# Latent queries in six weight tiles instead of eight, rotary rows on GpSimd and ScalarE, and two means moved

**Trace summary.** The page is one execution under the profiler, slowest core; times in us unless marked ns, Lnnn a source line. Parts: engine busy times, 40 slices in busy tenths (PEclk is TensorE's granted clock), DMA queues, the critical chain, the costliest instruction groups (busy, mean ns, idle before and its releaser), DMA issues.

```text
span 1101.8 us, 13776 instructions
## 1 busy us (share of the span) xinstructions
PE 1091.3 (99%) x5148; PEld 882.0 (80%) x5148; DVE 557.4 (51%) x790; ACT 426.1 (39%) x679; POOL 104.0 (9%) x126
## 2 busy tenths in 40 slices
PE   9999999999999999999999999999999999999998
PEld 7787788888888888888878765788888888888887
DVE  6787967444344333242476589656334433453321
ACT  5756445333223222131456558545223322322110
POOL 6000000010001000000102023000001100100000
DMA  7513233333332323232233200233333233327431
GB/s 230 168 58 91 64 115 96 96 95 95 95 95 95 98 98 99 101 100 83 72 93 101 83 17 2 77 119 92 102 98 101 80 114 95 95 77 175 112 126 46
DMA packets 103241, 106.00 MB, mean 96 GB/s; under 512 B 26267, under 2 KB 79968, under 8 KB 103200
## 3 DMA queue, kind: packets, MB, share of 16 engines
q1 hardware_dynamic: 85488, 103.04, 30.2%
q10 hardware_dynamic: 16656, 2.10, 1.1%
q0 software_dynamic: 1056, 0.30, 0.1%
HBM read 101.23 MB, written 2.10 MB: 94 GB/s over the span
## 4 chain that ended last, share of the span: by engine, by line
PE 47%; DVE 2%; ACT 1%; issue 0%; ACTq 0%
PE ps L1766 15%; PE ps L1767 14%; PE ps L1768 14%; PE ps L2260 1%; PE ps L2232 1%; ACT o_p L1118 0%; PE ps L2246 0%; DVE tiny L1667 0%; DVE o_k L1595 0%; PE ps L2173 0%; PE ps L1818 0%; PE ps L1799 0%; PE ps L1811 0%; DVE o_p L1695 0%; PE ps L2103 0%
## 5 line engine op out<-in xcount | busy, mean ns | idle before, releaser
L1186 DVE TENSOR_TENSOR w_lo<-raw,w_hi 128x1024 fp32r<-128x1024 f32 (+2 forms) x192 | 224.6, 1175 | 397.6 <-ACT w_hi L727 396.0
L727 ACT ACTIVATE w_hi<-raw 128x1024 fp32r<-128x1024 f32 (+2 forms) x192 | 194.3, 1016 | 446.7 <-PE ps L1768 417.0
L1766 PE MATMUL ps<-h_hi,w_hi 128*128 128x512 f32 x912 | 357.6, 392 | 0.0
L1767 PE MATMUL ps<-h_lo,w_hi 128*128 128x512 f32 x912 | 355.1, 389 | 0.0
L1768 PE MATMUL ps<-h_hi,w_lo 128*128 128x512 f32 x912 | 355.1, 389 | 0.0
L1766 PEld LDWEIGHTS ps<-h_hi,w_hi 128*128 128x128 f32 x912 | 171.2, 188 | 39.5 <-issue 4.4
L1768 PEld LDWEIGHTS ps<-h_hi,w_lo 128*128 128x128 f32 x912 | 171.2, 188 | 36.0
L1767 PEld LDWEIGHTS ps<-h_lo,w_hi 128*128 128x128 f32 x912 | 171.2, 188 | 35.5 <-issue 0.5
L610 POOL TENSOR_TENSOR ffn_t<-ffn_t,row_scale 128x512 f32<-128x512 f32 x40 | 50.9, 1294 | 604.7 <-ACT ffn_t L941 604.7
L1767 PE MATMUL ps<-w_lo,act_hi 128*128 128x512 f32 (+1 forms) x178 | 68.8, 387 | 0.0
L1768 PE MATMUL ps<-w_hi,act_lo 128*128 128x512 f32 (+1 forms) x178 | 68.8, 387 | 0.0
(11 more groups left out here) (334 smaller groups left out, 1169.8 us busy)
## 6 DMA issues: line engine op xcount, KB each, us to landing
raw<-in_w_ffn_in SPq DMA_DIRECT2D x88, 512.0 KB, 3.5
raw<-in_w_ffn_out SPq DMA_DIRECT2D x44, 512.0 KB, 3.7
raw<-in_e_w_in SPq DMA_DIRECT2D x17, 512.0 KB, 3.8
raw<-in_o_w_in SPq DMA_DIRECT2D x8, 512.0 KB, 3.6
raw<-in_o_w_out SPq DMA_DIRECT2D x8, 512.0 KB, 3.5
raw<-in_e_w_out SPq DMA_DIRECT2D x8, 256.0 KB, 3.8
raw<-in_e_w_out SPq DMA_DIRECT2D x4, 512.0 KB, 4.1
out_tok<-x_blocks ACTq DMA_DIRECT2D x16, 128.0 KB, 2.5
```

Of the source, the lines that this page charges most:

```text
L727: ins = act.activation(dst, src, ACT.Copy)
L1186: ins = TT(dst, src, high, ALU.subtract)
L1766: MM(dst, st_hi, mv_hi, start=start, stop=False)
L1767: MM(dst, st_hi, mv_lo, start=False, stop=False)
```

**Old kernel.**

| what | before |
|---|---|
| median of 3 runs | 1103.95 us |
| profiled execution, its own time | 1103.62 us |
| span in its trace | 1101.8 us |
| TensorE matmuls busy | 1091.3 us (99%), 5148 instructions |
| VectorE busy | 557.4 us (51%) |
| ScalarE busy | 426.1 us (39%) |
| GpSimd busy | 104.0 us (9%) |
| granted TensorE clock, mean | 1.0 of full speed |

**Task.**

```python
c_u, c_v, cq, ckv, kr = jnp.split(h @ o_w_in, O_SPLITS, axis=-1)
yc = spatial_gating(jax.nn.gelu(c_u), jax.nn.gelu(c_v), o_spatial, o_spatial_bias, o_v_gain)
...
q = (rmsnorm(cq, q_a_gain) @ w_uq).reshape(b, s, 8, 64 + 32)       # w_uq: 384 x 768
q_nope = rmsnorm(q[..., :64], q_gain[:64])
q_rope = apply_rope(rmsnorm(q[..., 64:], q_gain[64:]), cos, sin)
...
q = jnp.concatenate([q_nope, q_rope], axis=-1) * (96 ** -0.5)
k = jnp.concatenate([k_nope, k_rope of all heads], axis=-1)
sc = jnp.einsum('bqhd,bkhd->bhqk', q_blk, k)
```

**Patch.** The eight heads' 64 plain channels are packed two heads to a tile (four tiles), and their 32 rotary channels four heads to a tile (two tiles): three loads of two tiles take the place of four. The third query load moves ahead of the last three loads of the gate input; the second round of sums and both spreads go between the two slices of those loads. ScalarE evicts each query tile with its gain; VectorE multiplies by the spread roots; GpSimd multiplies the rotary rows by the two tables, and ScalarE copies the turned half into place. The spatial gates start bank by bank, and the value tiles are ordered anew among sums and spreads. In the first layer the roots of the first two query tiles (`M_EQ`) go ahead of the key's squares; in the second layer the mean of `cq` is taken one weight load later. The rotation of the shared key is folded into one accumulated product.

```diff
-O_CQ, O_CKV, O_CV, O_UKV, O_OUT = 92, 96, 100, 112, 114
-O_UQ, O_CU = (104, 105, 110, 111), (106, 107, 108, 109)
-N_LOADS = 188
+FFN_IN = (26, 121)
+FFN_OUT = (70, 165)
+O_CQ, O_CKV, O_CV, O_UKV, O_OUT = 92, 96, 100, 111, 113
+O_UQ, O_CU = (104, 105, 107), (106, 108, 109, 110)
+N_LOADS = 187
...
+    def rope_row(h):
+
+        return 64 * (1 - h % 2) + 32 * (h // 2 % 2)
...
-            he, ho = 96 * 2 * j, 96 * (2 * j + 1)
-            sp.dma_start(dst[:, :, 0:96], src[:, :, he:he + 96]).then_inc(raw_landed[n % 2], 16)
-            sp.dma_start(dst[:, :, 128:160], src[:, :, ho + 64:ho + 96]).then_inc(raw_landed[n % 2], 16)
-            sp.dma_start(dst[:, :, 192:256], src[:, :, ho:ho + 64]).then_inc(raw_landed[n % 2], 16)
+            if j == 1:
+                for h in range(HEADS):
+                    c = P * (h // 4) + rope_row(h)
+                    sp.dma_start(dst[:, :, c:c + 32], src[:, :, 96 * h + 64:96 * h + 96]).then_inc(raw_landed[n % 2], 16)
+            else:
+                for i in range(4):
+                    h = 2 * j + i
+                    sp.dma_start(dst[:, :, 64 * i:64 * i + 64], src[:, :, 96 * h:96 * h + 64]).then_inc(raw_landed[n % 2], 16)
...
+        pool.memset(mean32[:, :], 0.0).then_inc(columns_set, 1)
+        pool.wait_ge(columns_set, 2)
+        for a in range(0, P, 32):
+            pool.memset(mean32[a:a + 32, a:a + 32], 1 / 32).then_inc(columns_set, 1)
...
-        uq_swap(2)
-        uq_swap(3)
+        for r in range(2):
+            pool.wait_ge(oq_scaled, 5 + r)
+            if r:
+                pool.wait_ge(oq_turned, 5)
+            pool.tensor_tensor(kr[:, r, :], q_rope[:, r, :], tables[:, TAB_TURN:TAB_TURN + S], ALU.mult).then_inc(oq_turned, 1)
+            pool.wait_ge(oq_turned, 5 * r + 1)
+            for h in range(4 * r, 4 * r + 4):
+                a = rope_row(h)
+                pool.tensor_tensor(o_q[a:a + 32, h, :], q_rope[a:a + 32, r, :], tables[a:a + 32, TAB_KEY:TAB_KEY + S], ALU.mult
+                                   ).then_inc(oq_turned, 1)
...
+        rms(M_EQ, ps[:, 6, :], 1)
+        rms(M_EQ + 1, ps[:, 7, :], 1)
...
-        rms(M_EQ, ps[:, 6, :], 1)
-        rms(M_EQ + 1, ps[:, 7, :], 1)
...
-        def q_squares(j, b0):
+        def q_tiles(j, b0):
 
             act.wait_ge(load_used, O_UQ[j] + 1)
             for i in range(2):
-                h = 2 * j + i
-                if h >= 4:
+                t = 2 * j + i
+                if t >= 4:
                     act.wait_ge(sums_ready, M_OQ + 1)
-                elif h >= 2:
+                elif t >= 2:
                     act.wait_ge(spatial_turned, 2)
-                act.activation(q_sq(h), ps[:, b0 + i, :], ACT.Square).then_inc(oq_squared, 1)
+                act.activation(q_sq(t), ps[:, b0 + i, :], ACT.Square).then_inc(oq_squared, 1)
+            for i in range(2):
+                dst = q_rope[:, i, :] if j == 1 else q_nope[:, j + i, :]
+                act.activation(dst, ps[:, b0 + i, :], ACT.Copy, scale=g_col(G_OQR if j == 1 else G_OQN)).then_inc(oq_gained, 1)
+
+        def q_place(r):
+
+            act.wait_ge(oq_turned, 5 * r + 1)
+            for h in range(4 * r, 4 * r + 4):
+                a = rope_row(h)
+                b = a - 32 if h // 2 % 2 else a + 32
+                act.activation(o_q[b:b + 32, h, :], kr[a:a + 32, r, :], ACT.Copy).then_inc(oq_placed, 1)
...
+        q_tiles(2, 6)
         through(107)
+        rms(M_OQ + 1, ps[:, 5, :], 1)
+        through(108)
         gelu_table()
         through(109)
+        q_place(0)
         for j in range(4):
             act.wait_ge(u_scaled, j + 1)
             act.activation(u_c[:, j, :], u_c[:, j, :], ACT.Gelu_apprx_tanh).then_inc(u_ready, 1)
-        q_squares(2, 4)
-        through(110)
+        act.wait_ge(u_ready, 1)
         rms_table()
-        q_squares(3, 6)
         yc_square(0)
+        key_squares(0)
         yc_square(1)
-        key_squares(0)
-        rms(M_OQ + 1, ps[:, 3, :], 1)
+        q_place(1)
         yc_square(2)
         yc_square(3)
+        act.wait_ge(oq_turned, 10)
         key_squares(1)
...
+        e_norm(M_EQ, 6, e_q[:, 0, :], G_EQ)
+        e_norm(M_EQ + 1, 7, e_q[:, 1, :], G_EQ)
...
-        e_norm(M_EQ, 6, e_q[:, 0, :], G_EQ)
-        e_norm(M_EQ + 1, 7, e_q[:, 1, :], G_EQ)
...
-        def q_tiles(j, b0):
-
-            for i in range(2):
-                h = 2 * j + i
-                dve.wait_ge(oq_squared, h + 1)
-                tab = TAB_ODD if h % 2 else TAB_EVEN
-                STT(out=o_q[:, h, :], in0=ps[:, b0 + i, :], scalar=g_col(G_OQO if h % 2 else G_OQE),
-                    in1=tables[:, tab:tab + S], op0=ALU.mult, op1=ALU.mult).then_inc(oq_turned, 1)
-
-        def q_scale(r, banks):
+        def q_scale(r):
 
             dve.wait_ge(rs_spread, r + 1)
             dve.sem_inc(rs_used, 1)
-            for g, b in enumerate(banks):
-                h = 4 * r + g
-                TT(o_q[:, h, :], ps[:, b, :], o_q[:, h, :], ALU.mult).then_inc(oq_scaled, 1)
+            dve.wait_ge(oq_gained, 6 if r else 4)
+            for h in range(4 * r, 4 * r + 4):
+                a = 64 * (h % 2)
+                TT(o_q[a:a + 64, h, :], ps[a:a + 64, 4 + h // 2 % 2, :], q_nope[a:a + 64, h // 2, :], ALU.mult
+                   ).then_inc(oq_scaled, 1)
+            if r == 0:
+                for i in range(2):
+                    TT(q_rope[:, i, :], ps[:, 6 + i, :], q_rope[:, i, :], ALU.mult).then_inc(oq_scaled, 1)
...
+        rms(M_OQ + 1, ps[:, 5, :], 1)
         through(108)
+        q_scale(0)
+        q_scale(1)
         dve.wait_ge(load_used, O_CU[3] + 1)
+        dve.wait_ge(oq_scaled, 10)
         for j in range(4):
             TT(u_c[:, j, :], ps[:, j, :], row_scale[:, :], ALU.mult).then_inc(u_scaled, 1)
-        through(109)
-        q_tiles(2, 4)
-        through(110)
         dve.wait_ge(biases_loaded, 48)
-        dve.wait_ge(gates_mixed, 1)
         for j in range(4):
+            dve.wait_ge(gates_mixed, j + 1)
             STT(out=yc[:, j, :].rearrange("p (n i) -> p n i", n=QT), in0=ps[:, j, :].rearrange("p (n i) -> p n i", n=QT),
                 scalar=g_col(G_V + j), in1=gate_bias[:, j:j + 1, :].broadcast_to([P, QT, P]),
                 op0=ALU.mult, op1=ALU.add).then_inc(gates_ready, 1)
         yc_gate(0)
         yc_gate(1)
-        q_tiles(3, 6)
+        through(109)
+        key_gains_0()
         yc_gate(2)
         yc_gate(3)
-        key_gains_0()
-        rms(M_OQ + 1, ps[:, 3, :], 1)
         yc_sum(1)
         yc_sum(2)
-        q_scale(1, (0, 1, 2, 3))
         rms(M_OK, ps[:, 4, :], 1)
         yc_sum(3)
...
-        def spread(m, banks):
+        def spread(m, banks, ropes=0):
 
             pe.wait_ge(rs_ready, m + 1)
             for g, b in enumerate(banks):
-                ins = MM(ps[:, b, :], sel[32 * g:32 * g + 32, :], rs_of(m)[32 * g:32 * g + 32, :], start=True, stop=True)
+                w = sel32 if g >= len(banks) - ropes else sel
+                ins = MM(ps[:, b, :], w[32 * g:32 * g + 32, :], rs_of(m)[32 * g:32 * g + 32, :], start=True, stop=True)
             ins.then_inc(rs_spread, 1)
...
-            if j == 1:
+            if j == 2:
                 cq_mean()
...
-        def q_sums(r, bank):
-
-            pe.wait_ge(oq_turned, 4 * r + 4)
-            sums4(bank, [(mean_odd if g % 2 else mean_even)[:, 48:80] for g in range(4)], [q_sq(4 * r + g) for g in range(4)])
+        def q_sums_0():
+
+            pe.wait_ge(oq_gained, 4)
+            sums4(4, [mean64[:, 48:80]] * 2 + [mean32[:, 0:P:4]] * 2, [q_sq(t) for t in range(4)])
+
+        def q_sums_1():
+
+            pe.wait_ge(oq_squared, 6)
+            sums4(5, [mean64[:, 48:80]] * 4, [q_sq(t) for t in (4, 5, 4, 5)])
+
+        def q_spread_0():
+
+            pe.wait_ge(rs_step, M_OQ + 2)
+            pe.wait_ge(oq_gained, 6)
+            spread(M_OQ, (4, 5, 6, 7), 2)
+
+        def q_spread_1():
+
+            pe.wait_ge(oq_scaled, 4)
+            spread(M_OQ + 1, (4, 5))
...
         cu_load(0)
-        q_sums(0, 4)
-        cu_load(1)
-        spread(M_OQ, (4, 5, 6, 7))
-        cu_load(2)
-        cu_load(3)
-        pe.wait_ge(oq_scaled, 2)
-        q_load(2, 4)
-        pe.wait_ge(u_scaled, 4)
+        q_sums_0()
+        q_load(2, 6)
+        cu_load(1, q_sums_1)
+        cu_load(2, q_spread_0)
+        cu_load(3, q_spread_1)
         pe.wait_ge(cv_normed, 4)
         for g0 in range(0, 8, 2):
+            pe.wait_ge(u_scaled, g0 // 2 + 1)
             for t, g in ((t, g) for t in range(QT) for g in (g0, g0 + 1)):
                 a = 64 * (g % 2)
                 ins = MM(ps[a:a + 64, g // 2, t * P:(t + 1) * P], v_c[:, t, 64 * g:64 * g + 64], w_spT[:, g, :],
                          start=True, stop=True)
-        ins.then_inc(gates_mixed, 1)
-        pe.wait_ge(oq_scaled, 4)
-        q_load(3, 6)
+            ins.then_inc(gates_mixed, 1)
...
         key_tiles(0)
-        pe.wait_ge(gates_ready, 4)
-        q_sums(1, 3)
         key_tiles(1)
```

(122 more changed lines are left out.)

9 lines of the change are left out of this document (2 added, 7 removed).

**After the run.** Change in run time: +0.19%.

The changed kernel took 1106.41 us, the median of 20 runs (1104.66 to 1106.89), beside 1103.82 us for the kernel before in the same session (20 runs). The ratio is 1.0019, with a 95% interval of 1.0013 to 1.0025: 2.6 us lost where 3.8 us of gain was forecast. In 11 of the 20 runs the mean granted TensorE clock was 0.998 instead of 1.0; their median is 1106.75 us, that of the other nine 1105.45 us. So some 1.6 us of the loss are there at the full clock, and the lower clock adds about 1.0 us to the median. The profiled execution is one of those at 0.998.

A forecast was written before the change was run, and what follows sets the result against it. TensorE, 99% busy with matmuls, was taken to bound the kernel where the change acts. Removing 6.9 us and adding 3.1 us left a gain of 3.8 us: 1100.2 us, with 8 chances in 10 between 1097.6 and 1103.0 us.

The forecast's parts named there:

- the sum: Whole forecast: 6.9 us of TensorE time removed, 3.1 us added, leaving a gain of 3.8 us.
- waits of 1.7 us forecast: Key stretch: key sums standing about 1.5 us and first scores waiting 0.2 us.
- the two reorderings: First-layer root earlier, second-layer mean of cq one load later: waits of 1.4 and 0.9 us go, 2.3 us gained.
- the matmuls leave TensorE's stream: Query loads: two of eight query tiles go, 18 matmuls of 0.23 us, 4.1 us off the end.
- what leaves TensorE's stream there comes off the end: Through query and gate-input loads, TensorE runs matmuls back to back, so removed matmuls shorten the time and new waits lengthen it.
- Two of eight spreads gone, 0.5 us: Query spreads on TensorE: a quarter of two groups of 1.1 us saved, 0.5 us.
- The key sums wait about 1.5 us, for GpSimd and the placements: Key's second squares on ScalarE wait for ten GpSimd products and four placements, so key sums stand about 1.5 us.
- The first scores wait 0.2 us: First attention scores wait a little for the first key, 0.2 us added.
- The spatial gates stand 1.2 us: After the gate input's last load, TensorE waits for bank evictions of 0.7 us each, against 2.7 us of gates: about 1.2 us.
- The slower way that was named: GpSimd products taking 2.2 us, not 1.3, end 9 us later, mostly ahead of key sums: about 1107 us; no separate chance.

**Why the prediction was wrong.**

**The main cause.** The change takes 4.1 us of query matmuls off TensorE and gives back more than that, most of it in the stretch from the key tiles to the first attention scores (15.80 us before, 18.07 after), where TensorE stopped being the limit. There a chain of other engines' work sets the time: ScalarE squares the key tiles, TensorE sums them, ScalarE and VectorE make the root, TensorE spreads it, VectorE scales the first key. The new ScalarE order puts four rotary placements and two gate squares ahead of the second pair of key squares, which then began 8.4 us after the first key tile instead of 6.9, while the work that TensorE had to do beside the chain shrank by 2.4 us. TensorE stood 2.33 us ahead of the key sums, and its clock fell behind that. With the squares moved forward in ScalarE's order (and the second placements behind) the kernel took 1104.11 us instead of 1106.41, the wait was gone, and the first scores came 2.62 us earlier after the key tiles: about half of that is the order and half the clock, since the stretch took 16.73 us in the kernel with the mean of `cq` put back, which has the same order there and was profiled at full clock. The second cause is the later mean of `cq`, a mean of squares ahead of the query loads: with it and the order around it put back the kernel took 1104.59 us.

**How far the sum was off.** Forecast was a gain of 3.8 us, measured a loss of 2.6, so the sum missed by 6.4 us. About 3.4 us are in the key stretch (waits of 1.7 us forecast; 2.33, 0.88 and 0.54 us of waits and 1.3 us of lower clock measured), and about 3.4 us in the two reorderings (2.3 us of gain forecast, 1.1 us of loss measured).

**That the matmuls leave TensorE's stream: right, but not enough.** Six of eight query tiles remain, and from the first query load to the key tiles TensorE needs 43.88 instead of 44.47 us, although the second query sums and spread now lie in that stretch too. The step that failed is the general one, that what leaves TensorE's stream there comes off the end. It holds while TensorE runs without waiting. It was read from the query loads and carried over to the key stretch, where the kernel before had just enough matmuls to cover the chain: there the second squares ended at 644.49 us and the key sums began at 644.55.

**Two of eight spreads gone, 0.5 us: wrong, it saved nothing.** The sum took a quarter of the time of two groups of four spreads. But in the changed kernel the group of two spreads takes 1.06 us from its start to the next matmul, and the group of four took 1.07 us before.

**The key sums wait about 1.5 us, for GpSimd and the placements: the wait was there, its size and half of its reason were wrong.** It was 2.33 us. GpSimd's products took 1.29 us on 128 rows and 1.32 us on 32, as forecast, and had ended 4.9 us before the squares began. With them cut to 64 of 512 columns the kernel took 1106.65 us and the wait was 2.31 us. The placements alone were not the reason either: moved away, ScalarE stood 2.42 us for VectorE's third gate product and the wait was 2.19 us. The squares stood behind everything ahead of them in ScalarE's order; whether GpSimd's slowing of VectorE would count with the placements gone was not run. The Trainium skill, page "TensorE: Matmul & The Clock Gate", section "Architectural detail: the array is 16× 32×32, not 1× 128×128", calls the queues of ScalarE and VectorE strict first-in, first-out; the trace agrees, since the key's squares, whose tiles were finished at about 642.8 us, began at 645.41.

**The clock was no term of the sum.** Behind the wait TensorE ran at its lower level for a part of 645 to 650 us (mean granted clock 0.66). The key sums took 1.93 us instead of 1.06. In 11 of 20 runs of the changed kernel the mean clock of the whole run was 0.998, and these are 1.3 us slower by their medians (1106.75 against 1105.45 us); the others lie 1.6 us above the kernel before instead of 2.6. With the squares first, it was 1.0 in all ten runs.

**The first scores wait 0.2 us: too small.** They wait 0.88 us and then, inside the first head, 0.54 us more, most likely because the value tiles that had stood between the spread of the key's root and the scores now stand ahead of it; no run put them back.

**The two reorderings, an earlier root in the first layer and the mean of cq one load later, bring 2.3 us: wrong; they lost about 1.1 us.** Both waits did go, but neither order made the work behind it earlier. In the first layer the 1.38 us went into two waits, 0.66 and 0.86 us. In the second layer the mean one load later made the root of cq 1.7 us later; VectorE then freed the landing buffer for the first query load later, its transfer went out at 574.39 instead of 572.60 us, the root of the shared key came later, and the transposes of the spatial weights waited 1.33 us. Net, TensorE came to the query loads 0.9 us later. With the mean and the order around it put back alone the kernel took 1104.59 us, and with the key squares moved forward as well 1103.07 us, beside 1103.83 for the kernel before.

**The spatial gates stand 1.2 us: about right, by luck, on a wrong reading.** The wait is 1.02 us. The gates take 3.71 us in both kernels; the 2.7 us in the forecast came from a row that the edge of its window had cut (45 of 64 matmuls).

**The slower way that was named, GpSimd products of 2.2 us, did not happen.** They took 1.29 to 1.32 us. The time did end slower, but by another way: that 1106.4 us lies near the 1107 us given for it is chance. Of the forecast's 3.8 us of gain, 0.76 us remain in the kernel with the squares moved forward and the mean put back, with an interval that includes no gain.

What stays open: why the lower clock came in 11 of 20 runs after a wait of 2.33 us, in 7 of 10 and 3 of 10 after 2.31, and in 2 of 10 after 2.19. The kernel before shows it too, in 2 of 31 runs of one session, though its profile has no wait of over 1.4 us behind the start. Which of the first layer's orders is better was not tried by itself.

**What to carry to other kernels.**

When matmuls are taken from a stream that is 99% busy, look for the stretches in which those matmuls, or ones that the change moves, cover a chain of other engines; there the chain becomes the limit, and what has to be timed is its first link. An evicting engine works in its written order, so put what the next TensorE group needs ahead of what is needed later, and follow what you add to that engine down to the first thing that waits behind it. A wait that is taken away by asking later is not a gain until the work that follows from it has been traced to the next wait.

**What the runs showed of the hardware.**

Two of VectorE's products of two operands in SBUF took 1.66 us on average (up to 1.78) while GpSimd multiplied, and the two behind them, when GpSimd had ended, 0.68 us; with GpSimd's products cut short all four took 0.68 us. The products that read one operand from PSUM, beside the same GpSimd work, kept their time (0.748 us, 0.744 before). The Trainium skill, page "SBUF — State Buffer", section "SBUF: two separate sides", says that a VectorE operation with two SBUF inputs and a GpSimd operation that reads SBUF exclude each other for a whole instruction. The trace agrees: the longest product, 1.78 us, is its own 0.68 and most of a GpSimd product of about 1.3.

A GpSimd product of 32 partitions took as long as one of 128 (1.32 and 1.29 us for 512 columns), so that the eight small ones cost four times what their elements suggest. With 64 columns they took 0.32 us.

Four products of 32 rows each, into four PSUM banks (a spread), took TensorE as long as two: 1.07 and 1.06 us to the next matmul.

A single stand of TensorE of 2.33 us, until which it had been busy with matmuls, was followed by the lower clock in the profile of the changed kernel (0.66 in the 5 us behind it). A stand of 2.31 us at the same place left it at 1.0 in the profile of the kernel with the mean of cq put back. By the mean clock of whole runs it fell in 11 of 20 runs of the first and in 3 of 10 of the second.
